# The mixer results kept and split on the chip, output products begun among the last norms, and score products of attention made from split parts

## The edit

- The results of both scans stay in SBUF where they can. The state-space results (chunks 8 to 15) are split straight from `sz`, ScalarE making the high and VectorE the low parts, with no store and reload. The DeltaNet results (chunks 0 to 7) still come through `mst`, and are split during the last slots of the scan, the high parts by ScalarE, the low parts by GpSimd, the first four of them each ahead of a gating step (`LOWS`).
- The first two weight slabs of `out0` are loaded and split during the scan, their low parts by VectorE. TensorE makes the products of chunk 0 with tokens 0 to 7 between the sums of the last norms (`FILL`), then half of chunk 1, then the rest of both. The sums of the norms from the eighth on go to other PSUM banks. The phase change between the scan and `out0` is gone, and buffers are placed anew (not shown).
- In attention the score products on 64 rows (all of the differential attention, the rotated part of the other) are made of three fp32r passes, interleaved between the two halves of the array, in place of one float32 product. ScalarE makes the high and GpSimd the low parts of queries and keys.
- The first head's queries, keys and values are loaded during the last projections of layer 1, and TensorE no longer waits for the phase change before attention; later heads are loaded in smaller portions, each as its buffer comes free.

```diff
+        def mixed_tokens(c, t0, t1):
+
+            a = (c + 8) % 16
+            if t0 < LAT:
+                return MhL[:, a, t0:t1], MlL[:, c, t0:t1] if c < 8 else szl[c // 4 - 2][:, c % 4, t0:t1]
+            return MhC[:, c, t0 - LAT:t1 - LAT], MlC[:, c, t0 - LAT:t1 - LAT] if c < 8 else szl[c // 4 - 2][:, c % 4, t0:t1]
+
+        def first_mixed(pe, k, s0, s1):
+
+            n0, ns, u0, c0 = S["out0"]
+            lw, ll = wide(Wh[(n0 + k) % 2], 16, P), wide(Wl[(n0 + k) % 2], 16, P)
+            if s0 == 0:
+                slab_ready(pe, n0 + k, 0)
+                if k:
+                    pe.wait_ge(sig("sd_m"), past("sd_m") + 24)
+                else:
+                    pe.wait_ge(sig("ss_ln"), past("ss_ln") + 7)
+                    pe.wait_ge(sig("sd_gm"), past("sd_gm") + 24)
+            product(pe, k, u0 if s0 == 0 else None, lambda c: (lw[:, c, :], ll[:, c, :]), mixed_tokens, 16, T,
+                    ready=lambda s: pe.wait_ge(sig("mix_lo"), past("mix_lo") + s + 1), done="gemm_done" if s1 == 16 else None, span=(s0, s1))
...
+        LOWS = {(1, 1): (0,), (1, 2): (1,), (1, 3): (2,), (1, 0): (3,)}
+        FILL = {(13, 0): 2, (13, 1): 4, (14, 0): 6}
...
-                for x in SFIN.get(i - 1, ()):
+                for y, x in enumerate(SFIN.get(i - 1, ())):
                     squares(i, x)
+                    if (i, y) in FILL:
+                        first_mixed(pe, 0, FILL[(i, y)], FILL[(i, y)] + 2)
+                if i == 12:
+                    first_mixed(pe, 0, 0, 2)
...
-                parts = ((0, 0, 512, b0, 0), (1, 0, 256, b0 + 1, 256), (1, 256, T, b0 + 2, 0), (0, 512, T, b0 + 1, 0))
+
+                def part(b, t0, t1, bank, c, h, l, first, last, rows=slice(0, P)):
+                    tq = slice(x * P, (x + 1) * P) if kind == "da" else slice((2 * x + b) * P, (2 * x + b + 1) * P)
+                    passes = ((h[0], h[1]), (h[0], l[1]), (l[0], h[1]))
+                    return lambda y: nc.tensor.matmul(ps[:, bank, c:c + t1 - t0], passes[y][0][rows, tq], passes[y][1][rows, t0:t1],
+                                                      start=first and y == 0, stop=last and y == 2, skip_group_check=True)
+
+                def four(h, l, first, last, split):
+                    return [part(b, t0, t1, bank, c, h, l, first and (b, t0) != (0, 512), last,
+                                 slice(64 * b, 64 * b + 64) if split else slice(0, P))
+                            for b, t0, t1, bank, c in ((1, 0, 256, b0 + 1, 256), (0, 0, 512, b0, 0), (0, 512, T, b0 + 1, 0), (1, 256, T, b0 + 2, 0))]
                 if kind == "ml":
-                    for b, t0, t1, bank, c in parts:
-                        tq = slice((2 * x + b) * P, (2 * x + b + 1) * P)
-                        nc.tensor.matmul(ps[:, bank, c:c + t1 - t0], mq[hh][:, tq], mk[hh][:, t0:t1], start=((b, t0) != (0, 512)), stop=False,
-                                         skip_group_check=True)
-                for y, (b, t0, t1, bank, c) in enumerate(parts):
-                    half = slice(64 * b, 64 * b + 64)
-                    if y == 3:
-                        pe.wait_ge(sig("at_half"), past("at_half") + 12 * i + n + 1)
-                    if kind == "da":
-                        q_, k_, tq = aq[hh], ak[hh], slice(x * P, (x + 1) * P)
-                    else:
-                        q_, k_, tq = mr[hh], mkr, slice((2 * x + b) * P, (2 * x + b + 1) * P)
-                    ins = nc.tensor.matmul(ps[:, bank, c:c + t1 - t0], q_[half, tq], k_[half, t0:t1], start=(kind == "da"), stop=True,
-                                           skip_group_check=True)
-                    if y == 1:
+                    for b, t0, t1, bank, c in ((1, 0, 256, b0 + 1, 256), (0, 0, 512, b0, 0), (0, 512, T, b0 + 1, 0), (1, 256, T, b0 + 2, 0)):
+                        nc.tensor.matmul(ps[:, bank, c:c + t1 - t0], mq[hh][:, (2 * x + b) * P:(2 * x + b + 1) * P], mk[hh][:, t0:t1],
+                                         start=((b, t0) != (0, 512)), stop=False, skip_group_check=True)
+                    parts = four((mrh[hh], krh), (mrl[hh], krl), False, True, True)
+                else:
+                    parts = four((aqh[hh], akh[hh]), (aql[hh], akl[hh]), True, True, True)
+                for y in range(3):
+                    ins = parts[0](y)
+                    if y == 2:
                         ins.then_inc(sig("at_half"), 1)
+                    parts[1](y)
+                pe.wait_ge(sig("at_half"), past("at_half") + 12 * i + n + 1)
+                for y in range(3):
+                    parts[2](y)
+                    ins = parts[3](y)
                 ins.then_inc(sig("at_s"), 1)
...
+            def mixed_high(c):
+
+                if c < 8:
+                    act.wait_ge(sig(f"mix_in{c % 4}"), 16 * (c // 4) + 16)
+                    lat, ctx = mst[c % 4][:, 0:LAT], mst[c % 4][:, LAT:T]
+                else:
+                    g = c // 4 - 2
+                    act.wait_ge(sig("ss_out"), past("ss_out") + max(n + 1 for n, x in enumerate(FINS) if x[0] == g))
+                    lat, ctx = sz[g][:, c % 4, 0:LAT], sz[g][:, c % 4, LAT:T]
+                nc.scalar.activation(MhL[:, (c + 8) % 16, :], lat, ACT.Copy)
+                nc.scalar.activation(MhC[:, c, :], ctx, ACT.Copy).then_inc(sig("mix_hi"), 1)
...
+                if i == 11:
+                    act.wait_ge(sig("sd_d"), past("sd_d") + 24)
+                    hi_slab(act, S["out0"][0], 0)
+                if i == 12:
+                    act.wait_ge(sig("sd_y"), past("sd_y") + 12)
+                    act.wait_ge(sig("ss_x"), past("ss_x") + 20)
+                    for c in range(4):
+                        mixed_high(c)
+                for y, x in enumerate(SFIN.get(i - 1, ())):
                     rooted(x)
+                    if i == 13:
+                        mixed_high(4 + y)
...
+            act.wait_ge(sig("ss_t"), past("ss_t") + 20)
+            act.wait_ge(sig("ss_ch"), past("ss_ch") + 20)
+            for c in range(8, 16):
+                mixed_high(c)
...
+        def act_high_da(act, i, hh):
+
+            act.wait_ge(sig("at_q0"), past("at_q0") + 64 * i + 32 * hh + 32)
+            nc.scalar.activation(aqh[hh][:, :], aqr[:, :], ACT.Copy)
+            nc.scalar.activation(akh[hh][:, :], akr[:, :], ACT.Copy).then_inc(sig("at_hd"), 1)
...
+            def mixed_low(c):
+
+                pool.wait_ge(sig("mix_hi"), past("mix_hi") + c + 1)
+                if c == 0:
+                    pool.wait_ge(sig("ss_ec"), past("ss_ec") + 20)
+                nc.gpsimd.tensor_tensor(MlL[:, c, :], mst[c % 4][:, 0:LAT], MhL[:, c + 8, :].bitcast(f32), ALU.subtract)
+                nc.gpsimd.tensor_tensor(MlC[:, c, :], mst[c % 4][:, LAT:T], MhC[:, c, :].bitcast(f32), ALU.subtract).then_inc(sig("mix_lo"), 1)
...
+                    for c in LOWS.get(x, ()):
+                        mixed_low(c)
                     gated(x)
+            for c in range(4, 8):
+                mixed_low(c)
...
+        def pool_low_da(pool, i, hh):
+
+            pool.wait_ge(sig("at_hd"), past("at_hd") + 2 * i + hh + 1)
+            nc.gpsimd.tensor_tensor(aql[hh][:, :], aqr[:, :], aqh[hh][:, :].bitcast(f32), ALU.subtract)
+            nc.gpsimd.tensor_tensor(akl[hh][:, :], akr[:, :], akh[hh][:, :].bitcast(f32), ALU.subtract).then_inc(sig("at_ld"), 1)
...
+            def slab_low(n):
+
+                dve.wait_ge(sig("slab_hi"), n + 1)
+                nc.vector.tensor_tensor(Wl[n % 2][:, :], raw[n % 2][:, :], Wh[n % 2][:, :].bitcast(f32), ALU.subtract).then_inc(sig("slab_lo"), 1)
+
+            def mixed_low(c):
+
+                dve.wait_ge(sig("mix_hi"), past("mix_hi") + c + 1)
+                dve.wait_ge(sig("mix_lo"), past("mix_lo") + c)
+                g = c // 4 - 2
+                dve.wait_ge(sig("ss_out"), past("ss_out") + max(n + 1 for n, x in enumerate(FINS) if x[0] == g))
+                lat, ctx, ll, lc = (t[g][:, c % 4, w] for t in (sz, szl) for w in (slice(0, LAT), slice(LAT, T)))
+                nc.vector.tensor_tensor(ll, lat, MhL[:, (c + 8) % 16, :].bitcast(f32), ALU.subtract)
+                nc.vector.tensor_tensor(lc, ctx, MhC[:, c, :].bitcast(f32), ALU.subtract).then_inc(sig("mix_lo"), 1)
...
+                if i == 11:
+                    slab_low(S["out0"][0])
+                if i == 14:
+                    slab_low(S["out0"][0] + 1)
...
-            phase_begin(sp, 5)
-            for jj in range(2):
-                load_slab(sp, S["out0"][0] + jj, 0)
-            sp.wait_ge(sig("mix_out"), 176)
-            for i in range(1, 4):
-                for j in range(4):
-                    sp.wait_ge(sig("mix_lo"), 4 * (i - 1) + j + 1)
-                    sp.dma_start(mst[j][:, :], mix_p[:, 4 * i + j, :]).then_inc(sig(f"mix_in{j}"), 16)
-                if i == 2:
-                    sp.dma_start(xT[:, 4:8, :], a["xT"][4:8].rearrange("k p t -> p k t")).then_inc(sig("x_back1"), 16)
+            sp.wait_ge(sig("mix_out"), 48)
```

(150 more changed lines are left out.)

126 lines of the change are left out of this document (54 added, 72 removed).

## The program it belongs to

```python
def even_mixer(...):                     # layer 0
    def merge(o_dn, y_ssd, x_ssd, z):
        z_dn, z_ssd = jnp.split(z.astype(f32), [DN_VW], axis=-1)
        o_dn = rms_norm(o_dn, dn_norm).reshape(bsz, n, DN_VW) * jax.nn.silu(z_dn)
        y = (y_ssd + ssd_d.astype(f32).reshape(SSD_GROUPS, grp, 1) * x_ssd).reshape(bsz, n, SSD_INNER) * jax.nn.silu(z_ssd)
        y = rms_norm(y.reshape(bsz, n, SSD_GROUPS, SSD_INNER // SSD_GROUPS), ssd_norm.reshape(SSD_GROUPS, -1)).reshape(bsz, n, SSD_INNER)
        return jnp.concatenate([o_dn, y], axis=-1).astype(z.dtype) @ w_out

def diff_attention(q, k, v, lam):        # layer 1, 8 heads; q and k in two halves of 64
    s = jnp.einsum("bqhcd,bkhcd->bchqk", qb.astype(jnp.float32) * scale, kf)
    p = jax.nn.softmax(s, axis=-1)
    return jnp.einsum("bhqk,bkhd->bqhd", p[:, 0] - lam * p[:, 1], vf)

def softmax_attention(q, k, v):          # layer 1, 8 heads; q and k of 128 + 64 (the rotated part)
    s = jnp.einsum("bqhd,bkhd->bhqk", qb.astype(jnp.float32) * scale, kf)
    return jnp.einsum("bhqk,bkhd->bqhd", jax.nn.softmax(s, axis=-1), vf)
```

## Where the time went without the edit

| | |
|---|---|
| time, median of 3 | 2969.39 us |
| the profiled execution's own time | 2968.45 us |
| its span | 2966.7 us |
| granted TensorE clock, mean | 0.957 |
| TensorE busy (PE) | 2734.2 us (92%) |
| VectorE busy (DVE) | 1056.8 us (36%) |
| ScalarE busy (ACT) | 1067.2 us (36%) |
| GpSimd busy (POOL) | 894.5 us (30%) |
| TensorE's share of the chain that ended last | 83% |

### Its profile

How to read it: one execution, slowest core, us unless ns; L and a number is a source line. 1 busy time by engine, 2 the same in 40 slices (tenths; PEclk the granted TensorE clock), 3 DMA queues, 4 the chain that set the end, 5 groups by cost and what they waited for, 6 DMA issues and landing times.

```text
span 2966.7 us, 42217 instructions
## 1 busy us (share of the span) xinstructions
PE 2734.2 (92%) x16512; PEld 2224.7 (75%) x16512; DVE 1056.8 (36%) x1819; ACT 1067.2 (36%) x1863; POOL 894.5 (30%) x422
## 2 busy tenths in 40 slices
PE   7999999687679589999999999999979998999999
PEld 5888888575655468788888876779756665888887
DVE  4655510656667401411111144211446563221111
ACT  4433321446366321311111134331645555232221
POOL 2222222534445352232322222121200004334443
PEclk9999999887789799999999999999989998999999
DMA  7444443103020241111121123333442221222222
GB/s 267 156 156 156 157 165 142 64 23 117 23 86 15 79 142 57 58 66 63 57 71 57 61 82 124 137 129 121 133 148 65 64 64 43 81 86 94 95 100 85
DMA packets 111040, 288.37 MB, mean 97 GB/s; under 512 B 9904, under 2 KB 41136, under 8 KB 104624
## 3 DMA queue, kind: packets, MB, share of 16 engines
q1 hardware_dynamic: 95920, 265.91, 26.1%
q10 hardware_dynamic: 14976, 20.45, 1.9%
HBM read 239.27 MB, written 47.05 MB: 97 GB/s over the span
## 4 chain that ended last, share of the span: by engine, by line
PE 83%; DVE 7%; ACT 4%; issue 2%; POOL 2%; DMA 1%; SPq 0%; ACTq 0%; POOLq 0%; DVEq 0%
PE ps L524 20%; PE ps L525 19%; PE ps L526 19%; PE ps L1277 3%; PE ps L1253 3%; PE ps L1265 2%; PE ps L1182 1%; PE ps L1243 1%; PE ps L981 1%; PE ps L668 1%; DVE ps L2370 1%; DVE Vall L2374 1%; PE ps L1153 1%; PE ps L1155 1%; PE ps L1154 1%
## 5 line engine op out<-in xcount | busy, mean ns | idle before, releaser
L505 POOL TENSOR_TENSOR Wl<-raws,Wh 128x2048 fp32r<-128x2048 f32 (+3 forms) x140 | 599.8, 4285 | 1746.5 <-ACT Wh L499 1746.5
L524 PE MATMUL ps<-Hh,Wh 128*128 128x512 f32 (+1 forms) x1792 | 620.0, 346 | 7.0 <-DVE xT L2589 4.1
L525 PE MATMUL ps<-Hl,Wh 128*128 128x512 f32 (+1 forms) x1792 | 613.0, 342 | 0.0
L526 PE MATMUL ps<-Hh,Wl 128*128 128x512 f32 (+1 forms) x1792 | 607.8, 339 | 0.0
L524 PEld LDWEIGHTS ps<-Hh,Wh 128*128 128x128 f32 x1792 | 338.8, 189 | 67.9 <-issue 18.7
L526 PEld LDWEIGHTS ps<-Hh,Wl 128*128 128x128 f32 x1792 | 337.3, 188 | 42.1
L525 PEld LDWEIGHTS ps<-Hl,Wh 128*128 128x128 f32 x1792 | 338.7, 189 | 37.5
L499 ACT ACTIVATE Wh<-raws 128x2048 fp32r<-128x2048 f32 (+3 forms) x140 | 247.2, 1766 | 237.7 <-PE ps L526 209.2
L2654 DVE TENSOR_TENSOR hdb<-sgb,ps 128x768 f32<-128x768 f32 (+1 forms) x44 | 36.1, 821 | 484.2 <-PE ps L526 484.2
L2578 DVE SCALAR_TENSOR_TENSOR xT<-ps,mod,xT 128x512 f32 (+1 forms) x82 | 52.2, 664 | 414.7 <-PE ps L526 414.7
L2306 DVE SCALAR_TENSOR_TENSOR ybuf<-ubuf,vec,ybuf 128x770 f32<-128x770 f32 x144 | 172.3, 1197 | 57.7 <-ACT ybuf L1496 43.3
(11 more groups left out here) (373 smaller groups left out, 4903.7 us busy)
## 6 DMA issues: line engine op xcount, KB each, us to landing
raws<-in_slabs SPq DMA_DIRECT2D x234, 512.0 KB, 4.6
ada<-in_ada SPq DMA_DIRECT2D x32, 1024.0 KB, 5.0
adb<-in_ada SPq DMA_DIRECT2D x16, 1024.0 KB, 5.5
chunks<-obuf ACTq DMA_DIRECT2D x52, 256.0 KB, 2.1
chunks<-obuf ACTq DMA_DIRECT2D x52, 128.0 KB, 1.9
chunks<-ebuf SPq DMA_DIRECT2D x17, 384.0 KB, 2.6
mst<-mix SPq DMA_DIRECT2D x16, 384.0 KB, 4.4
raws<-in_slabs SPq DMA_DIRECT2D x16, 384.0 KB, 3.8
```

Source lines behind the costliest of these rows:

```text
L505: nc.gpsimd.tensor_tensor(Wl[n % 2][:, 0:w], raw[n % 2][:, 0:w], Wh[n % 2][:, 0:w].bitcast(f32), ALU.subtract).then_inc(sig("slab_lo"), 1)
L524: nc.tensor.matmul(o, lhs(c)[0], rhs(c, t0, t1)[0], start=(s == 0), stop=False)
L525: nc.tensor.matmul(o, lhs(c)[0], rhs(c, t0, t1)[1], start=False, stop=False)
L526: last = nc.tensor.matmul(o, lhs(c)[1], rhs(c, t0, t1)[0], start=False, stop=(s == k - 1))
```

## Measured

Change in run time: -1.6%.

The changed kernel takes 2920.59 us, the median of 4 runs (2919.31 to 2923.24), against 2968.77 us before (2967.5 to 2973.91): 48.2 us less, a ratio of 0.9836 with a 95% interval of 0.9819 to 0.9853. The profiled execution has a span of 2918.8 us (2966.7 before) at a mean granted clock of 0.964 (0.957 before).

A forecast was written before the change was run, and what follows sets the result against it. The prediction took TensorE to bound the kernel wherever it is fed. Seam 36 us, attention start 14 us and scores 20 us summed to 70 us less, 2899 us, expected between 2874 and 2930 us.

The forecast's parts named there:

- The seam: Between the state-space scan and the output projection: 36 us saved, 26.4 us of TensorE's waits plus some 10 us of products.
- few us: Last norms at the seam: GpSimd's low parts ahead of its gating delay them by a few us, counted within 36 us.
- chunk 0 begun among the norms fills holes: Tail of the scan: first halves of two chunks, about 17 us of products, can fill TensorE's holes among the norms.
- some 10 us: At the seam: gain from products in the tail and at the low clock, added to 26.4 us of waits.
- 26.4 us of waits: At the seam: TensorE's waits for the split results, which were to mostly go.
- The entry into attention: Start of attention: loading the first head earlier saves 14 us of the 18.6 us wait for the values.
- SyncE's waits would hold up weight loads: Start of attention: SyncE's waits sit between weight loads, so 14 us was counted of the 18.6 us wait.
- The score products: In attention: twelve single passes on half rows save 0.4 us each of 48 times, 20 us.
- with the same overlap of the halves, 1.48 us: Score products: twelve passes, 2.15 us one after the other, take 1.48 us at the measured overlap factor 0.69.
- on an engine that is busy throughout: Score products in attention: TensorE is busy throughout, so 0.4 us less, 48 times, gives 20 us.

## Review

### Why the prediction was right, and where it was not

The kernel became 48.2 us faster where 70 us were forecast; direction and range held, and one term of the three was far too large.

**The seam: forecast 36 us, measured 31.1 us** (2969.07 to 2937.96 us with attention left as before). This is the main cause of the measured outcome. Before, the last norm ended at 1024.8 us, the first product started at 1040.1 us behind a phase change, a reload and the splitting, and the stage's last product started at 1197.1 us, 157.0 us later. Its first chunk of 16 steps took 36.4 us: TensorE waited 9.2 us in it for GpSimd's low parts of the tokens and 3.2 us for those of the next weights, and after each of its three longest waits it ran for some steps at the lower of its two clock levels (1.2 and 2.4 GHz; 512-column passes 0.43 us apart instead of 0.23, a granted clock of 0.50 from 1040 to 1045 us). Without the phase change and with weights and tokens split beforehand, but with no product among the norms, the first product started at 1028.3 us, the first 16 steps took 17.7 us, and the last product started at 1165.3 us: 11.8 us from the earlier start and 20.0 us from a stage that was fed throughout, 137.0 us long. The sums of the norms ended at 1028.6 us there, against 1022.9 us before, so the "few us" of delay that the forecast counted in were 5.7. Dropping the phase change, splitting early and keeping results on the chip were not tried one by one.

**The step "chunk 0 begun among the norms fills holes", part of the some 10 us that the seam's sum adds to the 26.4 us of waits, failed.** Leaving these products out gave 2918.88 us against 2920.59 us. TensorE takes its instructions in order, so a product that waits for GpSimd's low part (7.6 us of such waits) holds back the norm sums queued behind it: they ended at 1038.0 us with and at 1028.6 us without the products. The holes were filled at the price of a later end.

**The entry into attention: forecast 14 us, measured 13.9 us** (2937.96 us with attention as before, 2924.05 us with the early entry and plain products). That the two agree is luck, because the reason for taking 14 us and not 18.6 us was wrong. It was that SyncE's waits would hold up weight loads, but the last latent projection ended 32.1 us earlier than before, the seam's gain whole, and the wait of 18.6 us became 1.4 us. The loss came inside attention: from the first score product to the last attention result it took 290.9 us with the early entry and plain products, against 286.0 us with attention as before. TensorE's waits for VectorE's scaled probabilities were 5.1 us against 1.2 us, and the one for the first exponentials 3.1 us against 1.3 us. The low clock at the entry cost the same before and after the change: before, the first 16 passes took 6.33 us where eight take 1.89 us later on; after, the first full-row products took 5.46 us instead of 2.74 us, at a granted clock of 0.83 in the window from 2140 to 2160 us (of the two levels, 1.2 and 2.4 GHz, the lower for part of it), in both cases after TensorE had waited.

**The score products: forecast 20 us, measured 3.5 us** (2924.05 us with plain products, 2920.59 us split). The failed step is "with the same overlap of the halves, 1.48 us": how far the halves overlap depends on the order of the passes. The item took 1.70 us against 1.82 us. In the order of the change a pass of 256 columns on one half stands beside one of 512 on the other, three such pairs, a wait, and three more: each pair takes as long as its long pass, 0.23 us, and the half with the short pass idles. The turn from the first three pairs to the second in TensorE's timeline of the changed kernel:

```profile
2263.40 0.28 PE L1301 MATMUL ps<-akh,aql 64*128 64x256 f32 x1
2263.40 0.39 PE L1301 MATMUL ps<-akl,aqh 64*128 64x512 f32 x1
2263.63 0.39 PE L1301 MATMUL ps<-akh,aql 64*128 64x512 f32 x1
2263.86 0.49 PE L1301 MATMUL ps<-akh,aqh 64*128 64x512 f32 x2
```

The last short pass starts at 2263.40 us, and its half gets nothing more until the next block starts at 2263.86 us. With the passes ordered so that each half has its next one at once, the same twelve take 1.28 us, and the kernel 2906.55 us, 14.0 us less. That edit moves the wait between the blocks too, but in the rows above the second block starts 0.23 us after the last long pass, on the half that this pass leaves, so the wait held up nothing that they show.

The Trainium skill, "TensorE: Matmul & The Clock Gate", Part 3, "The mechanism", says that matmuls of different row groups overlap while starts and ends keep strictly to program order. By that rule a pass for the idle half cannot start ahead of one that stands before it in the program and waits for the busy half. The starts in the trace agree, and the new order was worth 0.42 us an item; the profile's ends of matmuls are modelled and show nothing here.

**The step "on an engine that is busy throughout" was incomplete.** TensorE waited for VectorE's scaled probabilities 1.2 us before, 5.1 us with the early entry, the splitting and plain products, 6.4 us after the change and 10.9 us with the new order. So these waits came with the splitting, whose cost in attention the forecast put at nothing, and shorter products exposed more of them. Most of them go back to GpSimd, which makes the low parts of queries and keys: while it subtracts, VectorE's scaling takes 2.1 us instead of 0.62. With that work taken from GpSimd (the scores then lack their low parts), and the same number of passes left on TensorE in the new order, the waits were 2.0 us and the kernel took 2895.56 us, 11.0 us less. The timeline of GpSimd and VectorE in the changed kernel, early in attention, shows the hold:

```profile
2157.49 1.83 POOL L2259 TENSOR_TENSOR akl<-akr,akh 128x768 fp32r<-128x768 f32 x1
...
2157.66 2.08 DVE L2940 TENSOR_SCALAR prb<-prb,stat 128x768 f32<-128x768 f32 x1
```

The scaling starts 0.17 us after GpSimd's subtraction and ends at 2159.74 us, 0.42 us after it, whereas alone it takes 0.62 us: for most of the time that both ran, it stood still. The Trainium skill, "SBUF — State Buffer", "SBUF: two separate sides", calls the ports that the two engines share "an exclusive lock, not a bandwidth split", taken for a whole instruction by whichever starts first, a GpSimd instruction or a VectorE one in a mode that uses two ports or with two inputs in SBUF. These rows agree, and so does the maximum over PSUM, which has no input in SBUF: the one at 2138.99 us took 1.76 us beside GpSimd's subtractions from 2138.63 us on, and none of the 48 took more than 1.76 us, after the change or before.

### What to carry to other kernels

When short passes on separate rows of the array are to overlap, write the order down as two queues and give each its next pass before the other's long one ends; the new order of the same passes was worth 14 us here. Filling a gap of an in-order engine with work that has waits of its own moves the gap to what stands behind it: compare where the last of the old work ends. Before giving an elementwise helper to GpSimd, look for scaling instructions, or ones with two inputs in SBUF, on VectorE in the same microseconds: they took over three times as long beside it here (2.1 us instead of 0.62, 3.93 us instead of 1.14).

### What the runs showed of the hardware

VectorE's norm scaling (four instructions, two SBUF inputs each) took 1.14 us in a quiet stretch and 3.93 us beside GpSimd's subtractions, in VectorE's timeline of the changed kernel:

```profile
1014.66 3.93 DVE L2693 SCALAR_TENSOR_TENSOR sz<-xT,vec,srs 128x128 f32<-128x128 f32 x4 [0.22 <-ACT srs L1793]
...
1038.75 1.14 DVE L2693 SCALAR_TENSOR_TENSOR sz<-xT,vec,srs 128x128 f32<-128x128 f32 x4 [2.10 <-ACT srs L1793]
```

It holds the other way too. GpSimd's subtraction of 256 columns, 0.75 us in the median, took 2.77 us at 1032.95 us, while VectorE made a slab's low parts (2.94 us from 1032.19 us). The row is from GpSimd's timeline of the changed kernel:

```profile
1032.95 2.77 POOL L2232 TENSOR_TENSOR MlC<-mst,MhC 128x256 fp32r<-128x256 f32 x1
```
